# The head of an eight-core encoder block: queue order, columns carried with x, and the place of the x sums

## The chip, the cores and the metric

The kernel runs on the eight cores of one Trainium2 chip. Each core has five engines with instruction streams of their own: TensorE (PE; its weight loads are listed as PEld), VectorE (DVE), ScalarE (ACT), GpSimd (POOL) and SyncE (SP), which only issues DMAs here. They wait for each other by semaphores. ScalarE and GpSimd can issue DMAs too. The metric is the device time of the slowest core in microseconds, lower is better. The cores exchange nothing.

## The reference

One layer of a streaming encoder block over 2048 tokens of 1024 features, float32:

```
u = rms_norm(h, g_pre_mix);  z = u @ w_in     # GLU input a, b | q | k | v | gates
c = silu(layer_norm(causal_depthwise_conv(a * sigmoid(b))))   # 31 taps
y_conv = c @ w_conv_out
q, k = rope(q, positions), rope(k, positions) # angle = positions * inv_freq
y_attn = sliding_window_sink_attention(q, k, v) @ w_attn_out
h = h + rms_norm((sig(gA) * y_conv + sig(gB) * y_attn) @ w_out)
h = h + rms_norm((gelu(causal_conv3(u2 @ w_gate)) * (u2 @ w_val)) @ w_down)
h = h + (p @ w_ple) * sigmoid(h @ w_ple_gate)
```

What matters for the change is the beginning: the norm of x, the rope angles, and the GLU part of `u @ w_in`.

## The kernel before

Each core computes 256 tokens of its own and needs 128 earlier ones for attention and convolution, so x is a window of 384 columns, features on the partitions, in eight tiles of 128 features (`x_win`).

Products are made in three passes to keep float32 accuracy. A weight block is 128 partitions by 1024 numbers (eight 128x128 tiles, 512 KB). SyncE loads it into one of eight slots of `w_stage`; ScalarE (for three blocks VectorE) rounds it to `w_hi`; GpSimd writes the rest `w_lo = w_stage - w_hi` over it. In the same way ScalarE makes `u_hi` from x (scaled by the column `g_pre_mix`) and VectorE makes the rest `u_lo`. TensorE adds up hi x hi, hi x lo and lo x hi in PSUM. The root of the mean square of x is applied behind the product (`r_x`), so the products can start before the sum of the squares is known.

The GLU part has four pairs of output tiles. Pairs 1 and 2 are made together, from blocks 0 to 3: for each u tile k (eight of them) four matmuls with `u_hi` and `w_hi`, four with `u_lo`, four with `w_lo`, 96 matmuls of 288 columns in all. Each of the blocks holds the weights of two u tiles, and these blocks are rounded, and their rests made, in halves. The third pair has blocks 4 and 5 (each 16 matmuls with `w_hi`, then eight with `w_lo`), the fourth 6 and 7. `by_tile` writes these; its argument `between` puts a function behind the first block of a group.

The x sums are one matmul (`x_sums`, L931; float32, shown as two) of `ssum` with a constant matrix, which spreads the sum of the squares to all partitions. Ahead of it ScalarE squares x, and VectorE adds the squares (L1254, `x_total` L1258). Behind it come ScalarE's root (L475, L478), VectorE's `r_x`, the scaling of the pairs and, with ScalarE's sigmoid, the GLU product (L1336, `glu_done`). Pair 4 writes to the banks of pair 2's first tile and waits for the first `glu_done`.

The rope angles are begun ahead of all this: positions (384 integers) are cast to float (L1269), spread to all partitions by a matmul (L922, `spread_positions`), and VectorE makes the angle and reduces it in eight dependent steps (`angle_start` three, `angle_reduced` two, `angle_rest` three); ScalarE makes sine and cosine. TensorE's first work is a warm-up: three matmuls of a constant (L918) ahead of the spread and one behind it.

The order of the work is written by hand for each engine; within an engine it is fixed. At the start the queues hold, in this order:

- SP: the first twelve columns (gains, `inv_freq`, `sin_sign`, `half_pi`, `eps`; 6 KB), the positions, blocks 0 and 1 in halves, blocks 2, 3, 4, the other columns, blocks 5 to 7, and then block after block as slots come free.
- ACT: four loads of two x tiles each.

The lines that matter are these: L386 and L381 are SP's loads of halves and blocks, L505 ScalarE's rounding of a half, L450 that of a block, L493 `u_hi`, L1245 `u_lo`, L1209 VectorE's rounding, L425 `w_lo`, L867 the matmuls of `by_tile`.

Of the kernel before, what the change touches and what calls it, by code (L numbers as in the profile page):

```python
# [27 lines left out]
CORES = 8  # L28
# [33 lines left out]
B_GLU = 0  # L62
IN_HALVES = 2
B_QKV = B_GLU + 2 * NC
# [45 lines left out]
NCOL = sum(w for _, w in COLS.values())  # L110
EARLY = COLS["conv_w"][0]


# [11 lines left out]
def build_kernel(nc, x, p, positions, weights, columns, identity, out):  # L125
    with ExitStack() as ctx:
# [33 lines left out]

        x_win = sb("x_win", [P, KD_, W], F32)
        at = region(2 * 4 * 2 * NC * T)
# [52 lines left out]
        half_conv = sb("half_conv", [P, P], F32)  # L215
        pos_f = trig[0:1, 1]
        col = sb("col", [P, NCOL], F32)
        warm = before_ffn("warm", [P, W])
# [43 lines left out]

        def column(name, i=0):
            first, n = COLS[name]
            return col[:, first + i:first + i + 1]

# [55 lines left out]
        def sems(names):  # L322
            return [sem(name) for name in names.split()]

        gains_loaded, const_loaded, ident_loaded, pos_loaded, p_loaded, out_stored = sems(
            "gains_loaded const_loaded ident_loaded pos_loaded p_loaded out_stored")
        x_loaded = [sem(f"x_loaded_{k}") for k in range(KD_ // 2)]
        lo_half, pos_float, pos_spread = sems("lo_half pos_float pos_spread")
        half_loaded = [sem(f"half_loaded_{n}") for n in range(IN_HALVES)]
# [46 lines left out]
        @block.sync  # L376
        def _(sp):
            def load_block(n):
                if n >= SLOTS:
                    sp.wait_ge(block_done, n - SLOTS + 1)  # L380
                sp.dma_start(w_stage[:, n % SLOTS].rearrange("p k n -> p (k n)"), weights[n]).then_inc(  # L381
                    w_loaded[n % SLOTS], 16)

            def load_half(n, i):

                sp.dma_start(w_stage[:, n, 4 * i:4 * i + 4].rearrange("p k n -> p (k n)"),  # L386
                             weights[n][:, 4 * P * i:4 * P * (i + 1)]).then_inc((half_loaded[n], w_loaded[n])[i], 16)
# [6 lines left out]
            for n in range(IN_HALVES, 4):  # L394
                load_block(n)
            load_block(4)
            sp.dma_start(col[:, EARLY:], columns[:, EARLY:]).then_inc(const_loaded, 16)
            for n in range(5, SLOTS):
# [42 lines left out]
        def _(act):  # L441
# [38 lines left out]
            def warm_sine():  # L480
                copy(warmed[:, :], col[:, 0:1], ACT.Sin, scale=0.0)

# [228 lines left out]
            round_half(0, 0)  # L711
            x_tiles(0)
            round_half(0, 1)
            for k in range(1, KD_ // 2):
                x_tiles(k)
                round_half(k, 0)
                round_half(k, 1)
                if k > 1:
                    x_squares(k - 2)
            x_squares(2)  # L720
            x_squares(3)
            sines()
            warm_root()
# [119 lines left out]
        def _(pe):  # L843
# [14 lines left out]
            def by_tile(n0, banks, hi, lo, cols, hi_there, lo_there, depth=8, rests_last=False,  # L858
# [46 lines left out]
                if rests_last:  # L905
# [220 lines left out]
            pe.wait_ge(setup, SETUPS)  # L1126
            warm_up(3)
            spread_positions()
            warm_up(1)
            by_tile(B_GLU, GLU_BANK[0] + GLU_BANK[1], u_hi, u_lo, [GLU_COLS] * 4, u_hi_ready, u_lo_ready, in_halves=True)  # L1130
            x_sums()
            for j in range(2, NC):
                if j == 2:
                    pe.wait_ge(trig_ready, 2)
                else:
                    pe.wait_ge(glu_done, 1)
                by_tile(B_GLU + 2 * j, GLU_BANK[j], u_hi, u_lo, [GLU_COLS] * 2, u_hi_ready, u_lo_ready)
            for j in range(PAIRS + 2):
# [65 lines left out]
        def _(dve):  # L1204
# [66 lines left out]
            def angle_start():  # L1271
                dve.wait_ge(gains_loaded, 16)
                dve.wait_ge(pos_spread, 1)
                trig_link(V.tensor_scalar(angle[:, :], pos_rows, column("inv_freq"), None, ALU.mult))
                trig_link(V.tensor_scalar(turns, angle[:, :], float(1 / TWO_PI), MAGIC, ALU.mult, ALU.add))
# [325 lines left out]
            positions_float()  # L1601
            angle_start()
            angle_reduced()
            u_rest(0)
            u_rest(1)
            angle_rest()
            for f in range(2, KD_):
                u_rest(f)
            round_block(B_GLU + 4)
            for f in range(2, KD_):  # L1610
# [235 lines left out]

def tile_pairs(tiles):

    return np.ascontiguousarray(tiles.reshape(P, KD_ // 2, 2, -1).transpose(1, 0, 2, 3))

# [28 lines left out]
```

## Time and profile before

| | |
|---|---|
| median of 3 runs | 389.57 us (389.5 to 389.68) |
| the profiled execution | 389.38 us |
| span of its slowest core (5), first to last instruction | 387.6 us |
| spans of the other cores | 386.9 to 387.5 us |
| TensorE busy | 377.6 us, 97% of the span |
| GpSimd, ScalarE, VectorE busy | 83%, 62%, 59% |
| chain that ended last | PE 91%, DVE 3%, DMA 3%, ACT 2% |

The profile is one execution, of the slowest core where nothing else is said. Times in its rows are counted from the core's first instruction. In a timeline row the first number is the start, the second how long the row's instructions took together (xN is their number), and the bracket says how long the engine stood idle before and what ended that. "issue" is a wait for nothing that the profile shows. PEclk is TensorE's granted clock as a share of full speed.

### The profile page before, as it was taken

Reading aid. Unit: us, or ns where it says so; the run is one execution under the profiler, and the core shown is the slowest. Engines: PE = TensorE matmul, PEld = TensorE weight load, DVE = VectorE, ACT = ScalarE, POOL = GpSimd, SP = SyncE. Lnnn points to the kernel's source line nnn. Section 1 sums busy time; section 2 is a strip of 40 time slices with the busy share of each in tenths; the row PEclk is TensorE's granted clock in tenths of the full one; section 3 lists DMA queues with packets and bytes.
Section 4 is the critical chain, followed back from the end, with each engine's and each line's share of the span. In section 5 each row is a group of like instructions: output and inputs, shape, how many; then the busy total and the mean of one; then the engine's idle time right before and its main releaser. Section 6 shows DMA issues by size and latency. Waiting matters only on the chain.

```text
span 387.6 us, 7849 instructions; the slowest of 8 cores (386.9 to 387.6 us)
## 1 busy us (share of the span) xinstructions
PE 377.6 (97%) x3053; PEld 370.0 (95%) x3053; DVE 229.0 (59%) x536; ACT 238.7 (62%) x439; POOL 321.6 (83%) x300
## 2 busy tenths in 40 slices
PE   5989999999999999999999999999999999999996
PEld 2989999999899999999999999999999999999995
DVE  4878999999968642493556777755553002011942
ACT  2868594799597844783655564566665244447741
POOL 0879997489999796997569899999999897799950
PEclk9799999999999999999999999999999999999999
DMA  7993454444344655535555556555555555555211
GB/s 184 338 324 124 165 170 157 164 153 157 128 162 169 204 173 177 196 121 188 187 172 190 186 171 207 168 190 186 169 199 182 185 191 175 200 176 184 88 56 54
DMA packets 20198, 67.55 MB, mean 174 GB/s; under 512 B 2369, under 2 KB 3650, under 8 KB 20162
## 3 DMA queue, kind: packets, MB, share of 16 engines
q1 hardware_dynamic: 18434, 64.44, 49.7%
q10 hardware_dynamic: 1728, 2.62, 2.3%
q8 instruction: 24, 0.39, 0.4%
q14 instruction: 12, 0.10, 0.1%
HBM read 66.00 MB, written 1.05 MB: 173 GB/s over the span
## 4 chain that ended last, share of the span: by engine, by line
PE 91%; DVE 3%; DMA 3%; ACT 2%; issue 1%; SPq 0%; DVEq 0%
PE ps L867 20%; PE ps L851 18%; PE ps L852 17%; PE ps L855 17%; PE ps L1119 3%; PE ps L1120 3%; PE ps L1118 3%; DMA w_stage<-in_weights 3%; PE ps L1066 1%; PE ps L1061 1%; PE ps L1045 1%; PE ps L1039 1%; PE ps L1038 1%; PE ps L1062 1%; DVE u_lo L1245 1%; ACT w_hi L505 1%
## 5 line engine op out<-in xcount | busy, mean ns | idle before, releaser
L425 POOL TENSOR_TENSOR w_lo<-w_stage,w_hi 128x512 fp32r<-128x512 f32 (+1 forms) x294 | 319.6, 1126 | 51.2 <-ACT w_hi L450 39.8
L450 ACT ACTIVATE w_hi<-w_stage 128x1024 fp32r<-128x1024 f32 x113 | 114.8, 1052 | 34.7 <-PE ps L867 18.4
L852 PE MATMUL ps<-y_lo,w_hi 128*128 128x258 f32 (+1 forms) x384 | 94.0, 283 | 0.0
L851 PE MATMUL ps<-y_hi,w_hi 128*128 128x258 f32 (+1 forms) x384 | 93.9, 282 | 0.0
L851 PEld LDWEIGHTS ps<-y_hi,w_hi 128*128 128x128 f32 x384 | 72.8, 190 | 0.0
L852 PEld LDWEIGHTS ps<-y_lo,w_hi 128*128 128x128 f32 x384 | 72.4, 188 | 0.0
L855 PE MATMUL ps<-y_hi,w_lo 128*128 128x258 f32 (+1 forms) x384 | 53.5, 281 | 0.0
L855 PEld LDWEIGHTS ps<-y_hi,w_lo 128*128 128x128 f32 x384 | 49.2, 189 | 0.0
L1314 DVE SCALAR_TENSOR_TENSOR ps<-conv_in,col,ps 128x258 f32<-128x258 f32 x116 | 48.5, 483 | 0.3
L851 PE MATMUL ps<-u_hi,w_hi 128*128 128x258 f32 (+1 forms) x176 | 45.4, 292 | 0.0
L852 PE MATMUL ps<-u_lo,w_hi 128*128 128x258 f32 (+1 forms) x176 | 44.4, 286 | 0.0
L851 PEld LDWEIGHTS ps<-u_hi,w_hi 128*128 128x128 f32 x176 | 33.1, 188 | 1.3 <-issue 1.0
L852 PEld LDWEIGHTS ps<-u_lo,w_hi 128*128 128x128 f32 x176 | 33.1, 188 | 0.0
L1489 DVE COPY acc<-ps 128x256 f32<-128x256 f32 x7 | 2.9, 420 | 43.6 <-PE ps L867 27.6
L1552 DVE SCALAR_TENSOR_TENSOR g_conv<-ps,col,g_conv 128x256 f32<-128x256 f32 x22 | 10.6, 484 | 26.0 <-ACT g_conv L673 26.0
L855 PE MATMUL ps<-u_hi,w_lo 128*128 128x258 f32 (+1 forms) x176 | 25.4, 286 | 0.0
L1119 PE MATMUL ps<-f_lo,w_hi 128*128 128x256 f32 x88 | 24.8, 281 | 0.0
L1120 PE MATMUL ps<-f_hi,w_lo 128*128 128x256 f32 x88 | 24.7, 281 | 0.0
L1118 PE MATMUL ps<-f_hi,w_hi 128*128 128x256 f32 x88 | 24.6, 280 | 0.0
L855 PEld LDWEIGHTS ps<-u_hi,w_lo 128*128 128x128 f32 x176 | 23.2, 188 | 0.0
L676 ACT ACTIVATE g_act<-g_conv 128x256 f32<-128x256 f32 x22 | 9.2, 419 | 22.5 <-DVE g_conv L1555 22.5
L867 PE MATMUL ps<-u_hi,w_hi 128*128 128x288 f32 x64 | 13.8, 320 | 3.5 <-ACT u_hi L493 3.5
(234 smaller groups left out, 709.8 us busy)
## 6 DMA issues: line engine op xcount, KB each, us to landing
w_stage<-in_weights SPq DMA_DIRECT2D x120, 512.0 KB, 4.4
x_win<-in_x ACTq DMA_DIRECT2D x4, 384.0 KB, 7.5
w_stage<-in_weights SPq DMA_DIRECT2D x4, 256.0 KB, 10.7
out_h<-x_win ACTq DMA_DIRECT2D x8, 128.0 KB, 1.9
p_feat<-in_p SPq DMA_DIRECT2D x1, 256.0 KB, 14.3
col<-in_columns SPq DMA_DIRECT2D x1, 130.0 KB, 12.2
ident<-in_identity SPq DMA_DIRECT2D x1, 64.0 KB, 14.4
col<-in_columns SPq DMA_DIRECT2D x1, 6.0 KB, 2.2
```

The costliest lines, as they stand in the source:

```text
L425: last = nc.gpsimd.tensor_tensor(w_lo[:, slot, part], w_stage[:, slot, part], w_hi[:, slot, part].bitcast(F32), ALU.subtract)
L450: copy(w_hi[:, n % SLOTS], w_stage[:, n % SLOTS], ACT.Copy).then_inc(hi_ready["act"], 1)
L676: copy(g_act[:, t % 2], g_conv[:, t % 2], ACT.Gelu_apprx_tanh).then_inc(gelu_ready, 1)
L851: nc.tensor.matmul(to, w_hi[:, slot, k], hi[:, k, cols], start=(k == 0), stop=False)
L852: nc.tensor.matmul(to, w_hi[:, slot, k], lo[:, k, cols], start=False, stop=False)
L855: last = nc.tensor.matmul(to, w_lo[:, slot, k], hi[:, k, cols], start=False, stop=(k == 7))
L867: return nc.tensor.matmul(bank(banks[o], width), w[:, (n0 + i) % SLOTS, k % per_block * n + o], x[:, k, cols[o]], start=start, stop=stop)
L1118: nc.tensor.matmul(to, w_hi[:, slot, at % 8], f_hi[:, k], start=(k == 0), stop=False)
L1119: nc.tensor.matmul(to, w_hi[:, slot, at % 8], f_lo[:, k], start=False, stop=False)
L1120: last = nc.tensor.matmul(to, w_lo[:, slot, at % 8], f_hi[:, k], start=False, stop=(k == NF - 1))
L1314: V.scalar_tensor_tensor(dst, src, column("conv_w", t + j * TAPS), old, ALU.mult, ALU.add).then_inc(conv_tap, 1)
L1552: V.scalar_tensor_tensor(g_conv[:, n], gate[:, 1:1 + OWN], column("ffn_w", FTAPS * t + 1), g_conv[:, n], ALU.mult, ALU.add).then_inc(tap1_ ...
```

## The change

- SP's queue: the first columns and the positions are taken out, so that block 0's first half is its first load. Blocks 0 to 2 (not 0 and 1) come in halves, then 3, 4, 5, the other columns, 6, 7.
- The twelve columns travel in the rows of the first x load: x's tiles lie behind a head of 64 numbers (`x_all`), and `column` reads them there. The wait for `gains_loaded` is gone; who reads `g_pre_mix` has waited for x already.
- Positions, and `inv_freq` as a small tensor of its own (128 x 2), are loaded through GpSimd's queue, ahead of its first `w_lo`.
- Warm-up: two matmuls instead of three ahead of the spread, one behind it as before.
- VectorE: `u_lo` of tiles 0 and 1 stand behind `angle_start` instead of behind `angle_reduced`, tiles 2 to 5 behind that, and `angle_rest` ahead of tiles 6 and 7. It no longer rounds block 4.
- ScalarE: the first half of block k is rounded ahead of the x tiles 2k and 2k+1, squares are moved between, and block 4 is rounded behind the last squares.
- The x sums stand in the third pair, between block 4's 16 matmuls with `w_hi` and its eight with `w_lo`; `between` is now called there.

```
-IN_HALVES = 2
+IN_HALVES = 3
-BY_DVE = B_GLU + 4, B_CV + 1, B_CV + 2
+BY_DVE = B_CV + 1, B_CV + 2
...
-        x_win = sb("x_win", [P, KD_, W], F32)
+        x_all = sb("x_all", [P, HEAD + KD_ * W], F32)
+        x_head = x_all[:, 0:HEAD]
+        x_win = x_all[:, HEAD:].rearrange("p (k n) -> p k n", n=W)
...
-            sp.dma_start(col[:, 0:EARLY], columns[:, 0:EARLY]).then_inc(gains_loaded, 16)
-            sp.dma_start(pos_i[:, :], positions[0:1, :]).then_inc(pos_loaded, 16)
...
+            pool.dma_start(pos_i[:, :], positions[0:1, :]).then_inc(pos_loaded, 16)
+            pool.dma_start(inv_freq[:, :], columns[:, COLS["inv_freq"][0]:COLS["inv_freq"][0] + 2]).then_inc(inv_loaded, 16)
...
-                act.dma_start(x_win[:, 2 * k:2 * k + 2], x[k]).then_inc(x_loaded[k], 16)
+                if k == 0:
+                    act.dma_start(x_all[:, 0:HEAD + 2 * W], x[0]).then_inc(x_loaded[0], 16)
+                else:
+                    act.dma_start(x_all[:, HEAD + 2 * k * W:HEAD + 2 * (k + 1) * W], x[k][:, HEAD:]).then_inc(x_loaded[k], 16)
...
-            act.wait_ge(gains_loaded, 16)
             warm_sine()
...
+                    if i == 0 and between is not None:
+                        between()
                     if not (rests_last or in_halves):
                         rests(i)
-                    if i == 0 and between is not None:
-                        between()
...
-            warm_up(3)
+            warm_up(2)
             spread_positions()
             warm_up(1)
             by_tile(B_GLU, GLU_BANK[0] + GLU_BANK[1], u_hi, u_lo, [GLU_COLS] * 4, u_hi_ready, u_lo_ready, in_halves=True)
-            x_sums()
```

VectorE from the cast of the positions on, with what each row waits for (`trig` and `angle` are the angles, `u_lo` the rests of u). Before:

```order
L1269 CAST trig<-pos_i 1x384 [waits pos_loaded]
L1274 TENSOR_SCALAR angle<-ps,col 128x384 [waits pos_spread,gains_loaded]
L1275 TENSOR_SCALAR ps<-angle 128x384 [waits trig_step]
L1276 TENSOR_SCALAR ps<-ps 128x384 [waits trig_step]
L1280 SCALAR_TENSOR_TENSOR trig<-ps,angle 128x384 [waits trig_step]
L1281 SCALAR_TENSOR_TENSOR trig<-ps,trig 128x384 [waits trig_step]
L1245 SCALAR_TENSOR_TENSOR u_lo<-x_win,col,u_hi 128x384 [waits u_hi_ready,trig_step]
L1245 SCALAR_TENSOR_TENSOR u_lo<-x_win,col,u_hi 128x384 [waits u_hi_ready]
L1285 SCALAR_TENSOR_TENSOR ps<-ps,trig 128x384
L1286 TENSOR_SCALAR trig<-ps 128x384 [waits trig_step]
```

After:

```order
L1272 CAST trig<-pos_i 1x384 [waits pos_loaded]
L1277 TENSOR_SCALAR angle<-ps,inv_freq 128x384 [waits pos_spread,inv_loaded]
L1278 TENSOR_SCALAR ps<-angle 128x384 [waits trig_step]
L1279 TENSOR_SCALAR ps<-ps 128x384 [waits trig_step]
L1248 SCALAR_TENSOR_TENSOR u_lo<-x_all,u_hi 128x384 [waits u_hi_ready,trig_step]
L1248 SCALAR_TENSOR_TENSOR u_lo<-x_all,u_hi 128x384 [waits u_hi_ready]
L1283 SCALAR_TENSOR_TENSOR trig<-ps,angle 128x384
L1284 SCALAR_TENSOR_TENSOR trig<-ps,trig 128x384 [waits trig_step]
L1248 SCALAR_TENSOR_TENSOR u_lo<-x_all,u_hi 128x384 [waits u_hi_ready,trig_step]
L1248 SCALAR_TENSOR_TENSOR u_lo<-x_all,u_hi 128x384 [waits u_hi_ready] x3
```

Two links of the angles (L1280, L1281 before, L1283, L1284 after) moved from ahead of the first two `u_lo` to behind them.

TensorE at the end of the first group and the start of the third pair (`ssum` is the sum of the squares of x, `w_lo` the rests of the weights). Before:

```order
L867 MATMUL ps<-u_lo,w_hi 128x288 x4
L867 MATMUL ps<-u_hi,w_lo 128x288 x4
L931 MATMUL ps<-ssum,half_d 128x384
L867 MATMUL ps<-u_hi,w_hi 128x288 x2
L867 MATMUL ps<-u_lo,w_hi 128x288 x2
```

After:

```order
L870 MATMUL ps<-u_hi,w_hi 128x288 x2
L870 MATMUL ps<-u_lo,w_hi 128x288 x2
L934 MATMUL ps<-ssum,half_d 128x384
L870 MATMUL ps<-u_hi,w_lo 128x288 x8
L870 MATMUL ps<-u_hi,w_hi 128x288 x2
```

The matmul with `ssum` moved from behind the first group's last four matmuls to behind block 4's 16 with `w_hi`, ahead of its eight with `w_lo`.

ScalarE from the last x tiles to the first sigmoid (`glu_sg`). Before:

```order
L505 ACTIVATE w_hi<-w_stage 128x512 [waits w_loaded_3] x2
L513 ACTIVATE x_sq<-x_win 128x768 x3
L529 ACTIVATE sin_t<-trig,col 128x384 [waits trig_ready]
L531 ACTIVATE cos_t<-trig,col 128x384 [waits trig_ready]
L484 ACT_TABLE_LOAD
L484 ACTIVATE warmed<-half_d 128x1
L475 ACTIVATE r_row<-ps,col 128x384 [waits sums_ready]
L478 ACTIVATE r_sq<-r_row 128x384 [waits row_root]
L450 ACTIVATE w_hi<-w_stage 128x1024 [waits w_loaded_5]
L519 ACT_TABLE_LOAD
L519 ACTIVATE glu_sg<-ps 128x288 [waits glu_scaled]
```

After:

```order
L512 ACTIVATE w_hi<-w_stage 128x512 [waits w_loaded_3]
L520 ACTIVATE x_sq<-x_all 128x768 x2
L454 ACTIVATE w_hi<-w_stage 128x1024 [waits w_loaded_4]
L536 ACTIVATE sin_t<-trig,x_all 128x384 [waits trig_ready]
L538 ACTIVATE cos_t<-trig,x_all 128x384 [waits trig_ready]
L488 ACT_TABLE_LOAD
L488 ACTIVATE warmed<-half_d 128x1
L479 ACTIVATE r_row<-ps,x_all 128x384 [waits sums_ready]
L482 ACTIVATE r_sq<-r_row 128x384 [waits row_root]
L454 ACTIVATE w_hi<-w_stage 128x1024 [waits w_loaded_5]
L526 ACT_TABLE_LOAD
L526 ACTIVATE glu_sg<-ps 128x288 [waits glu_scaled]
```

Block 4's rounding (it waits for `w_loaded_4`) is new ahead of the sines; block 5's (`w_loaded_5`) stands behind the root, which waits for `sums_ready`, in both.

## Rows read from the trace of the kernel before

**Rows 1.** Cores view: span and mean granted clock of the slowest core.

```profile
core 5: 387.6 us, clock 0.990
```

**Rows 2.** Chain of waits, core 5, first 50 us: start, us, what.

```profile
21.55 1.71 DVE w_hi L1209
...
26.09 0.57 DVE ssum L1258
```

**Rows 3.** Timeline of core 5, 14 to 45 us: start, us, engine, line, operation, [idle <-releaser].

```profile
26.69 0.91 PE L931 MATMUL ps<-ssum,half_d 128*128 128x384 f32 x2 [1.13 <-DVE ssum L1258]
...
27.64 0.58 ACT L475 ACTIVATE r_row<-ps,col 128x384 f32<-128x384 f32 x1 [3.01 <-PE ps L931]
...
28.69 1.05 ACT L450 ACTIVATE w_hi<-w_stage 128x1024 fp32r<-128x1024 f32 x1
...
31.56 0.46 DVE L1336 TENSOR_TENSOR conv_in<-ps,glu_sg 128x288 f32<-128x288 f32 x1 [0.61 <-ACT glu_sg L519]
...
33.71 0.32 PEld L867 LDWEIGHTS ps<-u_hi,w_hi 128*128 128x128 f32 x2
```

**Rows 4.** Timeline of core 1, TensorE.

```profile
1.59 4.21 PE L918 MATMUL ps<-warm,half_d 128*128 128x384 f32 x6 [1.59 <-DVE ones_row L1599]
5.73 1.64 PE L922 MATMUL ps<-trig,ones_row 1*128 1x384 f32 x2
...
11.21 1.33 PE L867 MATMUL ps<-u_lo,w_hi 128*128 128x288 f32 x4 [1.28 <-DVE u_lo L1245]
...
16.17 1.16 PE L867 MATMUL ps<-u_hi,w_hi 128*128 128x288 f32 x4
17.13 0.74 PE L867 MATMUL ps<-u_lo,w_hi 128*128 128x288 f32 x4
...
25.71 0.69 PE L867 MATMUL ps<-u_hi,w_lo 128*128 128x288 f32 x4
26.24 0.81 PE L931 MATMUL ps<-ssum,half_d 128*128 128x384 f32 x2
```

**Rows 5.** Timeline of core 5, first 14 us.

```profile
0.74 0.37 SPq L389 DMA_DIRECT2D col<-in_columns  x1
...
1.17 0.41 SPq L390 DMA_DIRECT2D pos_i<-in_positions  x1
...
1.63 2.22 SPq L386 DMA_DIRECT2D w_stage<-in_weights  x4
...
3.69 0.35 DVE L1269 CAST trig<-pos_i 1x384 f32<-1x384 int32 x1 [2.01 <-DMA pos_i<-in_positions]
...
9.07 0.63 ACT L505 ACTIVATE w_hi<-w_stage 128x512 fp32r<-128x512 f32 x1 [4.57 <-DMA w_stage<-in_weights]
...
11.45 1.16 PE L867 MATMUL ps<-u_lo,w_hi 128*128 128x288 f32 x4
```

**Rows 6.** DMA queues of core 5, 2 to 4 us (q1 is SP's, q10 ScalarE's): packets, MB.

```profile
q10 hardware_dynamic: 190, 0.53, 114.0%
q1 hardware_dynamic: 68, 0.00, 2.9%
```

**Rows 7.** DMA queues of core 5, 4 to 6 us.

```profile
q1 hardware_dynamic: 32, 0.07, 22.9%
```

**Rows 8.** Timeline of core 1, VectorE.

```profile
1.51 0.17 DVE L1600 MEMSET half_conv<- 128x128 f32 x1
...
7.50 0.62 DVE L1274 TENSOR_SCALAR angle<-ps,col 128x384 f32<-128x384 f32 x1 [2.65 <-PE ps L922]
...
10.53 1.15 DVE L1245 SCALAR_TENSOR_TENSOR u_lo<-x_win,col,u_hi 128x384 fp32r<-128x384 f32 x2
```

**Rows 9.** Line 1245 on core 5: durations in ns, min/median/max.

```profile
L1245 DVE SCALAR_TENSOR_TENSOR u_lo<-x_win,col,u_hi x8: 617/1084/1650, 10.3 to 19.9; 128x384 fp32r<-128x384 f32 x8
```

**Rows 10.** Timeline of core 5, GpSimd, 20 to 34 us.

```profile
29.81 5.22 POOL L425 TENSOR_TENSOR w_lo<-w_stage,w_hi 128x512 fp32r<-128x512 f32 x4 [2.93 <-ACT w_hi L450]
```

**Rows 11.** Stretches of core 5: busy us of each engine, then PEclk, DMA.

```profile
26.00:27.00 1.00, 0.31 (x1) 0.30 (x2) 0.61 (x2) 0.00 (x0) 0.88 (x1) 1.00 0.84 311
```

More of the change, by code:

```diff
@@ L111 @@
 EARLY = COLS["conv_w"][0]
+HEAD = 64
 X, LN, POST, PRE, PF = range(5)
@@ L216, in build_kernel @@
         pos_f = trig[0:1, 1]
+        inv_freq = sb("inv_freq", [P, 2], F32)
         col = sb("col", [P, NCOL], F32)
@@ L264, in column @@
             first, n = COLS[name]
-            return col[:, first + i:first + i + 1]
+            return (x_head if first < EARLY else col)[:, first + i:first + i + 1]
         def column_range(name):
@@ L393, in _ @@
                 load_half(n, 1)
-            for n in range(IN_HALVES, 4):
+            for n in range(IN_HALVES, 6):
                 load_block(n)
-            load_block(4)
             sp.dma_start(col[:, EARLY:], columns[:, EARLY:]).then_inc(const_loaded, 16)
-            for n in range(5, SLOTS):
+            for n in range(6, SLOTS):
                 load_block(n)
@@ L708, in _ @@
             act.wait_ge(setup, SETUPS)
-            act.wait_ge(gains_loaded, 16)
             warm_sine()
[L711 to L714, printed above, removed]
+            for k in range(KD_ // 2):
+                round_half(k, 0)
                 x_tiles(k)
-                round_half(k, 0)
                 round_half(k, 1)
-                if k > 1:
-                    x_squares(k - 2)
-            x_squares(2)
+                if k != 1:
+                    x_squares(max(k - 1, 0))
             x_squares(3)
+            round_blocks(B_GLU + 5)
             sines()
@@ L1136, in _ @@
                     pe.wait_ge(glu_done, 1)
-                by_tile(B_GLU + 2 * j, GLU_BANK[j], u_hi, u_lo, [GLU_COLS] * 2, u_hi_ready, u_lo_ready)
+                by_tile(B_GLU + 2 * j, GLU_BANK[j], u_hi, u_lo, [GLU_COLS] * 2, u_hi_ready, u_lo_ready,
+                        between=x_sums if j == 2 else None)
             for j in range(PAIRS + 2):
@@ L1271, in angle_start @@
             def angle_start():
-                dve.wait_ge(gains_loaded, 16)
+                dve.wait_ge(inv_loaded, 16)
                 dve.wait_ge(pos_spread, 1)
-                trig_link(V.tensor_scalar(angle[:, :], pos_rows, column("inv_freq"), None, ALU.mult))
+                trig_link(V.tensor_scalar(angle[:, :], pos_rows, inv_freq[:, 0:1], None, ALU.mult))
                 trig_link(V.tensor_scalar(turns, angle[:, :], float(1 / TWO_PI), MAGIC, ALU.mult, ALU.add))
@@ L1602, in _ @@
             angle_start()
+            for f in range(2):
+                u_rest(f)
             angle_reduced()
-            u_rest(0)
-            u_rest(1)
+            for f in range(2, 6):
+                u_rest(f)
             angle_rest()
-            for f in range(2, KD_):
+            for f in range(6, KD_):
                 u_rest(f)
-            round_block(B_GLU + 4)
             for f in range(2, KD_):
@@ L1844, in features_first, with tile_pairs @@
     return np.ascontiguousarray(rows.reshape(len(rows), -1, P).transpose(2, 1, 0))
-def tile_pairs(tiles):
-    return np.ascontiguousarray(tiles.reshape(P, KD_ // 2, 2, -1).transpose(1, 0, 2, 3))
+def tile_pairs(tiles, columns):
+    pairs = tiles.reshape(P, KD_ // 2, 2 * W).transpose(1, 0, 2)
+    head = np.zeros((KD_ // 2, P, HEAD), np.float32)
+    head[:, :, 0:EARLY] = columns[:, 0:EARLY]
+    return np.ascontiguousarray(np.concatenate([head, pairs], axis=2))
 def kernel(x, p, positions, g_pre_mix, w_in, conv_dw_w, conv_dw_b, conv_ln_g, conv_ln_b, w_conv_out, attn_sinks,
@@ L1860 @@
     identity = np.eye(P, dtype=np.float32)
+    gains = [column_array(core, *(n[k][0] for k in ("g_pre_mix", "conv_dw_w", "conv_dw_b", "conv_ln_g", "conv_ln_b",
+                                                    "g_post_mix", "g_pre_ffn", "ffn_dw_w", "ffn_dw_b",
+                                                    "g_post_ffn", "attn_sinks"))) for core in range(CORES)]
     cores = [{
-        "x": tile_pairs(features_first(window(n["x"][0], core))),
+        "x": tile_pairs(features_first(window(n["x"][0], core)), gains[core]),
         "p": features_first(n["p"][0, 0][core * OWN:(core + 1) * OWN]),
@@ L1865 @@
         "weights": weights,
-        "columns": column_array(core, *(n[k][0] for k in ("g_pre_mix", "conv_dw_w", "conv_dw_b", "conv_ln_g", "conv_ln_b",
-                                                          "g_post_mix", "g_pre_ffn", "ffn_dw_w", "ffn_dw_b",
-                                                          "g_post_ffn", "attn_sinks"))),
+        "columns": gains[core],
         "identity": identity,
```

8 lines of the change are left out of this document (4 added, 4 removed).

## The prediction

> **What bounds the kernel now.** I read the cores first [rows 1]: they share nothing, and the slowest, core 5, sets the time; its span is 387.6 us, and the profiled run took 389.38, so 1.8 us lie around the span. The page gives TensorE 97% of the span, so the gain can only be where it is idle or at its lower clock, which is the first 30 us. The chain of waits shows that place [rows 2]: VectorE's u_lo, then its rounding of block 4 (1.71 us), then the running sums of x, and only then the x-sums matmul at 26.69, for which TensorE had been idle 1.13 us [rows 3]. From there TensorE runs to the end without a break worth naming: 387.6 - 26.69 = 360.9 us. On core 1 it is 387.0 - 26.24 = 360.8 with no idle time before that matmul [rows 4]. So the span is the start of the x-sums matmul plus a constant, and what has to be predicted is that start and the few us behind it.
>
> Ahead of it stands one group of 96 matmuls (blocks 0 to 3, twelve for each of eight u tiles). Its first four wait for w_hi and u_hi; the next four for u_lo of tile 0, which is ready at 11.45 on core 5 [rows 5] and 11.21 on core 1 [rows 4]. There are two causes. On core 5 the first weights, issued at 1.63, land only at about 9.05: ScalarE, idle for them, rounds at 9.07 [rows 5]. Their queue moved 0.00 MB between 2 and 4 us and 0.07 MB between 4 and 6 [rows 6, 7]. On core 1 u_lo itself came last, 1.28 us after TensorE was ready for it [rows 4]: VectorE does five links of the sines' chain (7.50 to 10.53) before the first u_lo [rows 8], and that chain starts behind three warm-up matmul pairs and the positions' spread [rows 4].
>
> **The clock.** Four matmuls take 17.13 - 16.17 = 0.96 us start to start on core 1, and later 26.24 - 25.71 = 0.53 [rows 4], the two levels of 1.2 and 2.4 GHz; the change falls at about 17.1, 6 us after the dense work began. So the 92 matmuls behind the first u_lo take 26.24 - 11.21 = 15.03 us on core 1, and on core 5, which the x sums held up, about 26.69 - 1.13 - 11.45 = 14.1 [rows 3, 5]. So the clock rose earlier there, and it may differ from core to core and from run to run; the slowest of eight is taken at core 1's 15.03.
>
> **The change part by part.**
>
> SP's queue: the columns (0.37 us of issue) and positions leave it, so the first weights are issued at 0.74 instead of 1.63 [rows 5], and nothing stands ahead of them in their queue. Sure are 0.9 us, a landing at 8.2; the 2 to 4 us in which the queue moved nothing [rows 6] say up to 4, a landing at 5. I take 3.5 to 4, since x, which headed its own queue, moved 0.53 MB in those 2 us [rows 6]. Then w_hi and u_hi of tile 0 are ready by 7; with 0.9 alone u_hi would be there at 9.3 (rival E). The third block in halves and ScalarE's order (a half block ahead of the x tiles) cost no instruction beyond three squares moved; weights and x tiles then run ahead of TensorE, which needs a new half only every 1.6 us at full clock, 2.9 at half.
>
> Warm-up, two pairs instead of three: six instructions took 4.21 [rows 4], so two pairs end at 1.59 + 2.8 = 4.4. The spread follows at once if the positions are there. From spread to the first link of the chain core 1 needs 7.50 - 5.73 = 1.77 [rows 4, 8]: 6.17. Five links took 10.53 - 7.50 = 3.03, so the three that still stand ahead of u_lo take 1.82: 7.99. One u_lo takes 0.62 alone and 1.08 to 1.65 beside GpSimd's w_lo [rows 9]; I take 0.8, mostly alone. The second four matmuls start at **8.8** instead of 11.2 to 11.45.
>
> The group: 8.8 + 15.03 = 23.8 at the slowest core, 22.9 at one whose clock rises as core 5's did.
>
> The x sums: they no longer stand behind the group but behind 16 matmuls of the third pair, 4 x 0.53 = 2.1 us [rows 4]. That is **26.0** at the slowest core, against 26.69. VectorE must have x_total by then: without the rounding of block 4 its chain, which ended at 26.09 + 0.57, ends at 26.66 - 1.71 = 24.9 at the latest [rows 2], and earlier with earlier u_hi, so it holds up only cores whose clock rose early. The rounding goes to ScalarE (1.05 us), which idles 3.0 us before the root [rows 3]; this costs nothing.
>
> What follows is the price. Block 5 is still rounded by ScalarE behind the root of the x sums: its w_hi ends at 28.69 + 1.05 = 29.74, which is 3.05 us after the sums' start [rows 3]. Before, TensorE had 24 matmuls of block 4 to do in that time. Now 16 of them are already done, so it does the eight that are left and stands idle for about 1.5 us. Then 16 matmuls (to 5.18), GpSimd's two pieces of w_lo (29.81 + 2 x 5.22 / 4 = 32.42, so 5.73 [rows 10]), and eight matmuls (1.07): the fourth pair starts **6.80** after the sums, against 33.71 - 26.69 = 7.02 [rows 3]. The first GLU product, which the fourth pair's banks also wait for, is done at 31.56 + 0.46, 5.33 after, and is not last. So of the move of the sums hardly anything is left: the 2.1 us of cover are given back as idle time behind them.
>
> Sum: 26.69 - 26.0 + 7.02 - 6.80 = 0.9 us. On the profiled run 389.38 - 0.9 = 388.5; the median, 0.19 above it, goes from 389.57 to **388.6**. Bounds: with the clock rising early on all cores, the sums start at 24.9 less what the u tiles gain, some 24.5, so 2.2 + 0.2 = 2.4 less, 387.2.
>
> Positions and inv_freq through GpSimd's queue: no row shows a DMA issued there. On SP the positions took 1.17 to about 3.66, 2.5 us [rows 5]; from 0.7 that is 3.2, and nothing is gained below 4.0 since the spread waits for the warm-up. The other end is the first weights' 7.4 us [rows 5], landing at 8.1, which would move the spread from 4.4 to 8.5. I take 3.5 to 4.0, nearest to the positions' own row, so no cost. If it is later, the warm-up pair, the group's first matmuls and VectorE's u_lo all stand behind it in their queues, and the cost is 1 us for each us.
>
> A rule speaks against this part. The rows show VectorE and GpSimd holding each other up on SBUF: u_lo takes 617 ns or 1650 [rows 9]. The Trainium skill (SBUF — State Buffer, section SBUF: two separate sides) says that a DMA issued from GpSimd's queue has its descriptors written by GpSimd's cores, which wait while VectorE has the port they share. By that rule VectorE's memsets, the last of which ends at 1.68 [rows 8], could hold the positions' descriptors back by up to 1 us: they would land at 4.2 to 5.0 instead of 3.2 to 4.0, and the sum would come out at 388.8 to 389.6 instead of 388.6. By the rows alone there is no such delay; none shows a DMA from that queue.
>
> **The rivals.**
> (B) *The positions come late.* The place is the spread on TensorE; price 1 us per us beyond 4.0. It takes the whole gain at 4.9, and from 5.7 on the kernel is slower by over 0.2% (0.8 us, about what a measurement of this kernel can tell from no change): at 6.0, 389.57 + 1.1 = 390.7. For it: two new small transfers, inv_freq of 128 rows of 8 bytes, compete with two full queues instead of one. Against: the positions' own row, 2.5 us behind x and a column transfer of 128 rows [rows 5].
> (C) *The clock rises early everywhere*, since the warm-up pair, the first four matmuls and the rest follow closely: then VectorE's x_total is last, 387.2 to 387.7. Against: some 0.6 us of idle time stay ahead of the first u_lo (8.8 against 7.2 + 0.96 for the matmuls before it), and all eight cores must do so.
> (D) *The clock falls in the third pair*: 1.5 us idle behind the sums and 0.5 ahead of block 5's w_lo. Before, 1.1 us of idle time left it at 1.00 [rows 11]. Each us spent at half costs 0.45 (0.53 against 0.96 [rows 4]); 3 us of it, half of what core 1 spent so, would cost 1.35: 390.0.
> (E) *The early head brings nothing*: the first weights land no earlier than 8 because the bandwidth at the start is what limits. Then u_hi at 9.3 and its four matmuls (0.96) put the second four at 10.2, 1.4 us later than my 8.8, but only on the cores whose weights come last, and core 5's clock rose early: 389.1 to 390.0, so about 389.6.
>
> **How the numbers follow.** Forecast 388.6 (388.2 to 389.0, by when the clock rises): 0.45. B: 0.25, of it 0.17 slower and 0.08 near no change. C: 0.15. E: 0.10. D: 0.05. Faster by over 0.2% is C and two thirds of the forecast: 0.46. Slower is D and most of B: 0.22. Between: 0.32. The range leaves out the earliest third of C and the later half of B: 387.4 to 390.4.
>
> **What would show it.** The second four matmuls of the group at 8.6 to 9.0 on all cores, the first half of block 0 rounded by 7; the spread at 4.4. The x-sums matmul between 24.5 and 26.0, on the slowest core without a wait for x_total. A new idle time of about 1.5 us before block 5's first matmul, put down to ScalarE's w_hi, and the fourth pair 6.8 us behind the sums. After that, 360.9 - 0.2 us to the end as before. I am wrong if the spread waits for the positions well beyond 4.4, if the first weights still land at 8, or if the clock is seen at half behind 18 us.

## The result, and the profile after

The changed kernel takes **394.09 us** (median of four runs, 393.71 to 394.57) against 389.62 for the kernel before on the same chip: ratio 1.0113, 95% interval 1.0100 to 1.0126. It is 4.5 us slower where 0.9 us faster was forecast, and outside the range.

| | before | after, predicted | after, measured |
|---|---|---|---|
| profiled run | 389.38 | 388.5 | 393.76 |
| span of the slowest core | 387.6 (core 5) | 386.7 | 391.8 (core 6) |
| first half of block 0 rounded at | 9.07 | by 7 | 6.24 |
| positions spread at | 5.11 to 5.73 | 4.4 | 9.86 |
| second four matmuls of the group at | 11.2 to 11.45 | 8.8 | 14.58 |
| x-sums matmul at | 26.69 | 26.0 | 31.24 |
| fourth pair behind it | 7.02 | 6.80 | 6.65 |
| from the x sums to the end | 360.9 | 360.7 | 360.6 |

The cores view of after (core, span, mean granted clock):

```profile
core 1: 391.0 us, clock 1.000
...
core 6: 391.8 us, clock 1.000
```

The chain of waits of core 6, its first 35 us (start, us, what), which answers to [rows 2]. It no longer begins with u_lo and the rounding of block 4, but with a transfer of 1 KB:

```profile
1.28 0.64 POOL pos_i L410
1.91 10.12 DMA inv_freq<-in_columns
...
12.06 0.63 DVE angle L1277
...
14.58 16.83 PE ps L870 x108
31.41 0.66 PE ps L934 x2
```

The DMA issues that start in the first 14 us of core 6 (queue, count, KB each, median us from issue to landing). The two small transfers on GpSimd's queue take 8 and 10 us:

```profile
x_all<-in_x ACTq DMA_DIRECT2D x1, 416.0 KB, 6.1
...
pos_i<-in_positions POOLq DMA_DIRECT2D x1, 1.5 KB, 8.2
inv_freq<-in_columns POOLq DMA_DIRECT2D x1, 1.0 KB, 10.1
```

The timeline of core 6 (start, us, engine, line, operation, idle time before it and what ended it), which answers to [rows 3 to 5, 8]:

```profile
1.28 0.64 POOL L410 DMA_DIRECT2D pos_i<-in_positions  x1 [0.83 <-POOLq L1880]
...
1.91 0.57 POOL L411 DMA_DIRECT2D inv_freq<-in_columns  x1
...
6.24 0.63 ACT L512 ACTIVATE w_hi<-w_stage 128x512 fp32r<-128x512 f32 x1 [1.46 <-DMA w_stage<-in_weights]
6.88 1.12 ACT L497 ACTIVATE u_hi<-x_all 128x384 fp32r<-128x384 f32 x2
...
9.46 0.35 DVE L1272 CAST trig<-pos_i 1x384 f32<-1x384 int32 x1 [7.78 <-DMA pos_i<-in_positions]
...
9.86 1.64 PE L925 MATMUL ps<-trig,ones_row 1*128 1x384 f32 x2 [5.34 <-DVE trig L1272]
...
12.06 0.62 DVE L1277 TENSOR_SCALAR angle<-ps,inv_freq 128x384 f32<-128x384 f32 x1 [2.25 <-DMA inv_freq<-in_columns]
...
14.58 1.33 PE L870 MATMUL ps<-u_lo,w_hi 128*128 128x288 f32 x4 [0.53 <-DVE u_lo L1248]
...
31.24 0.81 PE L934 MATMUL ps<-ssum,half_d 128*128 128x384 f32 x2
...
34.22 0.54 PE L870 MATMUL ps<-u_hi,w_hi 128*128 128x288 f32 x2 [1.11 <-ACT w_hi L454]
...
36.84 1.34 PE L870 MATMUL ps<-u_hi,w_lo 128*128 128x288 f32 x8 [0.22 <-POOL w_lo L429]
```

Weights and x did come early: ScalarE rounds at 6.24 and u_hi starts at 6.88. But TensorE stands idle for 5.34 us ahead of the spread, VectorE for 7.78 ahead of the cast and, behind it, another 2.25. The first 1.8 of these are the spread itself; the last 0.4 are for inv_freq, which came last on three of the eight cores. The 5.2 us by which the x sums start later than forecast is what the run lost; behind them everything is near the forecast, with 1.11 us idle ahead of block 5 (1.34 on the weight loads).

### The profile page after: what moved, and what is told of

Same layout as the page of the kernel before. It is cut to its first block, busy times and chain, and to the rows that moved or that the text cites. A ratio compares the mean times of both kernels' runs of the same rounds, so it can differ in the third digit from the quotient of the medians.

```text
span 391.8 us, 7846 instructions; the slowest of 8 cores (389.4 to 391.8 us)
## 1 busy us (share of the span) xinstructions
PE 379.2 (97%) x3051; PEld 370.7 (95%) x3051; DVE 226.3 (58%) x535; ACT 239.8 (61%) x440; POOL 323.0 (82%) x302
## 4 chain that ended last, share of the span: by engine, by line
PE 93%; DMA 3%; DVE 2%; POOL 1%; ACT 1%; issue 0%; DVEq 0%; POOLq 0%
PE ps L870 23%; PE ps L854 18%; PE ps L855 17%; PE ps L858 17%; PE ps L1122 3%; PE ps L1123 3%; PE ps L1121 3%; DMA inv_freq<-in_columns 3%; PE ps L1069 1%; PE ps L1064 1%; PE ps L1048 1%; PE ps L1042 1%; PE ps L1041 1%; PE ps L1065 1%; POOL w_lo L429 1%; PE ps L969 1%
## 5 line engine op out<-in xcount | busy, mean ns | idle before, releaser
L1555 DVE SCALAR_TENSOR_TENSOR g_conv<-ps,col,g_conv 128x256 f32<-128x256 f32 x22 | 10.6, 484 | 26.0 <-ACT g_conv L680 26.0
L858 PE MATMUL ps<-u_hi,w_lo 128*128 128x258 f32 (+1 forms) x176 | 25.4, 286 | 0.0
L680 ACT ACTIVATE g_conv<-ps,col 128x256 f32<-128x256 f32 x22 | 12.3, 558 | 7.4 <-DVE ps L1553 7.4
## 6 DMA issues: line engine op xcount, KB each, us to landing
w_stage<-in_weights SPq DMA_DIRECT2D x6, 256.0 KB, 12.3
```

The costliest lines, as they stand in the source:

```text
L680: copy(g_conv[:, t % 2], ps[:, up_bank(t)[0], REACH:T], ACT.Identity, bias=column("ffn_b", t), scale=column("ffn_w", FTAPS * t + 2)).then_ ...
L858: last = nc.tensor.matmul(to, w_lo[:, slot, k], hi[:, k, cols], start=False, stop=(k == 7))
L1555: V.scalar_tensor_tensor(g_conv[:, n], gate[:, 1:1 + OWN], column("ffn_w", FTAPS * t + 1), g_conv[:, n], ALU.mult, ALU.add).then_inc(tap1_ ...
```

## Experiments

Ratios are to the kernel before on the same chip, with 95% intervals; 0.1% is 0.39 us. Each variant is called by the label in its heading. Theories: (1) the positions' and inv_freq's way through GpSimd's queue is the loss, because their packets wait beside two full queues (1a) or because that way is slow by itself (2); (3) the loss lies elsewhere. More were formed on the way.

### e1: both small transfers at the head of SP's queue

```
# gpsimd: the two lines removed
+ sp.dma_start(pos_i, positions) ; sp.dma_start(inv_freq, columns[...])
  for n in range(IN_HALVES): load_half(n, 0); load_half(n, 1)
```

> Positions and inv_freq issued at the head of SP's queue instead of GpSimd's; nothing else differs from the changed kernel. Theory 1 (the two small transfers land late because of GpSimd's queue, and that is the whole loss): the positions land at 3.5 to 4.5 us, inv_freq by 5, the second four matmuls of the first group start at 9 to 10 us instead of 14.6, the x sums at 26 to 27, and the time is 388.5 to 390. Theory 3 (the loss lies elsewhere: weights and x share the bandwidth of the start, or the moved x sums cost): the second four matmuls still start behind 12 us and the time stays at 392 or above.

Ratio 1.0037 (1.0022 to 1.0051). Three quarters of a per cent come back, so the queue of the small transfers was most of the loss. But the second four matmuls start at 11.2 on the slowest core, not at 9 to 10, and 0.4% stay: on that core the first weights land only at 8.8.

### e2: the small transfers alone on the DMA engines

```
+ sp.wait_ge(inv_loaded, 16)    # ahead of the first weights
+ act.wait_ge(inv_loaded, 16)   # ahead of x
```

> The changed kernel with SP's and ScalarE's first loads waiting until inv_freq has landed, so the two transfers on GpSimd's queue have the DMA engines to themselves; VectorE's memsets stay where they were. Theory 1a (their packets wait behind those of two full queues): they land 2 to 3 us after their issue, by 5 us. Theory 2 (the way through GpSimd is slow by itself, its descriptors being held back or the transfer cut into many packets): they land 5 to 8 us after issue as in the changed kernel. The time itself is 5 to 8 us above the changed kernel's or, where the loads start at 5, some 3 to 5 above, and tells nothing.

One execution; core 6, timeline:

```profile
1.28 0.64 POOL L411 DMA_DIRECT2D pos_i<-in_positions  x1 [0.83 <-POOLq L1882]
...
1.51 0.17 DVE L1605 MEMSET half_conv<- 128x128 f32 x1
...
3.29 0.35 DVE L1274 CAST trig<-pos_i 1x384 f32<-1x384 int32 x1 [1.61 <-DMA pos_i<-in_positions]
3.89 3.31 SPq L391 DMA_DIRECT2D w_stage<-in_weights  x6
```

With empty engines the positions are there 2.0 us after their issue (1.28 to 3.29) and inv_freq too (1.92 to 3.89), on all eight cores. Theory 2 falls, 1a stands: it is the company of the two queues that takes the other 6 to 8 us. The memsets ran as in the changed kernel, so they are not what held the transfers back. The Trainium skill (SBUF — State Buffer, section SBUF: two separate sides) has GpSimd's descriptor writing wait for VectorE's hold of the shared port; a delay of that kind can be no more than a part of these 2.0 us.

What the company costs can be set beside another of its rules. On core 6 of after, from 7 to 10 us, 166 packets of ScalarE's queue took 51.8% of 16 engines' 3 us, 0.15 us each, and 148 of SP's 30.1%, 0.10 each. The Trainium skill (DMA: Bandwidth & Descriptors, section Queues, rings and completion order) says that a DMA engine goes round its queues and drains a whole packet of typically 9 to 17 descriptors from one before it turns to the next. If what the trace counts are those descriptors, one turn of both queues takes 9 to 17 times 0.25, 2.3 to 4.3 us (an estimate from that page's figure). The delay that the company makes, 8.2 less 2.0 us, is one and a half to nearly three such turns, more than the one turn that a transfer ready to go would wait by that rule. On core 6 GpSimd's queue moved no packet at all before 7.0 us. Whether its descriptors were written late or lay waiting is not shown, and no run here shows the turns, so how the company delays it stays open.

Although all loads start 3.1 us later here, this one execution took 393.14 us, no more than the changed kernel: its early head had brought nothing while the positions were late.

### e3: the kernel before, its positions alone moved to GpSimd's queue

```
- sp.dma_start(pos_i, positions)
+ pool.dma_start(pos_i, positions)
```

> The kernel before with its positions alone moved to GpSimd's queue; inv_freq stays in the column transfer on SP's queue. Theory 1: the positions land at 7 to 9.5 us instead of 3.6 to 4.5, the spread moves from 5.7 to 8 to 10, the second four matmuls from 11.2 to 13 to 14, and the time rises by 1.5 to 3 us, to 391 to 392.5. Theory 3: no change, 389.6, or slightly faster since the first weights are issued 0.4 us earlier.

Ratio 1.0087 (1.0074 to 1.0100), 3.4 us slower: a little over what was expected. Core 5, timeline:

```profile
1.26 0.64 POOL L407 DMA_DIRECT2D pos_i<-in_positions  x1 [0.81 <-POOLq L1871]
...
8.70 0.79 DVE L1269 CAST trig<-pos_i 1x384 f32<-1x384 int32 x1 [7.01 <-DMA pos_i<-in_positions]
```

This one line, alone on the kernel before, loses three quarters of what the whole change loses: VectorE has the positions at 8.70 against 3.69 in [rows 5].

### e4: both at the head of ScalarE's queue

```
# gpsimd: the two lines removed
+ act.dma_start(pos_i, positions) ; act.dma_start(inv_freq, columns[...])
  for k in range(KD_ // 2): load_x(k)
```

> Positions and inv_freq issued at the head of ScalarE's queue, ahead of x, instead of GpSimd's. Theory 1: they land at 3.5 to 5 us, x 0.9 us later than in the changed kernel, the first weights as there; second four matmuls at 9 to 10.5 us, time 388.5 to 390.5, within 0.5 of the variant on SP's queue. Theory 3: 392 or above.

Ratio 1.0035 (1.0023 to 1.0047), the same as e1, but the second four matmuls come later than expected, at 11.1 to 12.3. The reason is in the DMA queues from 1 to 4 us (q1 is SP's, q10 ScalarE's; packets, MB, share). First e1, core 3, then e4, core 6:

```profile
q10 hardware_dynamic: 205, 0.61, 67.2%
q1 hardware_dynamic: 138, 0.00, 2.7%
```

```profile
q1 hardware_dynamic: 287, 0.53, 60.1%
q10 hardware_dynamic: 97, 0.00, 1.9%
```

The queue that inv_freq heads moves nothing but small packets in these 3 us, whichever queue it is, and the other takes the engines: in e1 x's first rows land at 4.7 and the weights at 8.8, in e4 the weights at 3.7 and x at 10.4. That is the picture of [rows 6], where the early columns, 128 rows as well, head SP's queue.

### e5: positions alone on SP's queue, inv_freq read from x's first rows

```
# gpsimd: the two lines removed
+ sp.dma_start(pos_i, positions)           # ahead of the weights
- dve.wait_ge(inv_loaded, 16) ; ... inv_freq[:, 0:1]
+ dve.wait_ge(x_loaded[0], 16) ; ... column("inv_freq")
```

> The changed kernel with nothing on GpSimd's queue: the positions (one packet of 1.5 KB) head SP's queue, and inv_freq is read from the columns that ride in x's first rows anyway. Theory 4, from the two variants with inv_freq on SP's and on ScalarE's queue: what stalls a queue is a transfer of 128 packets of a few bytes, since behind inv_freq the queue moved 0.00 MB from 1 to 4 us and its first large piece landed at 8.8 (SP) or 10.4 (ScalarE). Then here the positions land by 3, the first weights at 5 to 7 and x's first rows at 5 to 7, the second four matmuls start at 9 to 9.7 instead of 11.2 to 12.3, and the time is 388.3 to 389.3. Theory 5 (any transfer ahead in a queue costs it this much): first weights at 8 or later, second four at 11 or later, 390.5 as with inv_freq.

Theory 4 holds: first weights at 5.8 to 7.6, x's first rows at 3.9 to 5.4, the second four matmuls at 8.7 to 10.0. DMA queues of core 7, 1 to 4 us, both moving:

```profile
q10 hardware_dynamic: 137, 0.42, 48.7%
q1 hardware_dynamic: 52, 0.10, 13.0%
```

But the time is not the forecast: ratio 1.0015 (1.0005 to 1.0024). On the slowest core, 7, TensorE starts the second four at 8.73 and yet the x sums at 27.33:

```profile
13.31 0.63 ACT L511 ACTIVATE w_hi<-w_stage 128x512 fp32r<-128x512 f32 x1 [1.82 <-DMA w_stage<-in_weights]
13.85 1.10 ACT L496 ACTIVATE u_hi<-x_all 128x384 fp32r<-128x384 f32 x2
...
14.59 0.77 PE L869 MATMUL ps<-u_hi,w_hi 128*128 128x288 f32 x4 [1.56 <-ACT u_hi L496]
...
19.31 1.11 ACT L496 ACTIVATE u_hi<-x_all 128x384 fp32r<-128x384 f32 x2
...
26.72 0.55 DVE L1260 TENSOR_TENSOR ssum<-ssum,ps 128x384 f32<-128x384 f32 x1
...
27.33 0.91 PE L933 MATMUL ps<-ssum,half_d 128*128 128x384 f32 x2
```

(The row at 26.72 is x_total.) Two things are late. ScalarE waits for the third half block with the second pair of x tiles, landed at 7.4, behind it in its order, and TensorE waits for the u_hi of those tiles: 1.56 us here, 0.99 to 1.56 on four of the eight cores. And the last u_hi stands at 19.31, so VectorE's x_total ends at 27.27, where the forecast had 24.9 at the latest; but TensorE, late itself, waits only some 0.05 us for it.

### e6: e5 with block 5 rounded ahead of the root

```
- round_blocks(B_GLU + 5) ; sines()
+ round_blocks(B_GLU + 6) ; sines()
```

> As the variant with the positions alone on SP's queue, and ScalarE rounds block 5 ahead of the sines and the root of the x sums instead of behind the root. If TensorE's idle 1.1 us ahead of block 5 (and 0.2 ahead of its w_lo) is a loss of its own, it goes: the fourth pair starts 5.4 us after the x sums (the first GLU product, 5.33, is then last) instead of 6.65, and the time is 1.0 to 1.3 us below that variant's. If the GLU chain or GpSimd's w_lo is as late anyway: within 0.3 us of it.

Ratio 1.0000 (0.9991 to 1.0010): 0.6 us below e5, less than the 1.0 to 1.3 expected. On core 0 the idle time ahead of block 5 is gone, and from the x sums to the first matmul of the attention blocks it is 25.79 to 38.01 = 12.2 us against 26.68 to 39.95 = 13.3 in e5; from there to the end it is 0.4 us more. That is taken back at one place, on every core: TensorE now reaches a group of the attention blocks before VectorE has written `q_block` (the rotated queries) and waits for it, where e5's TensorE came late enough. e6, core 0, weight loads:

```profile
53.87 0.19 PEld L853 LDWEIGHTS ps<-u_hi,w_hi 128*128 128x128 f32 x1 [0.32 <-DVE q_block L1365]
```

### e7 and e8: the x sums back behind the first group

```
# e7: on e5; e8: on e6
  by_tile(B_GLU, ..., in_halves=True)
+ x_sums()
- between=x_sums if j == 2 else None
```

> As the variant with the positions alone on SP's queue, and the x sums stand behind the first group again, as before the change. My prediction had the move worth 0.2 us of shorter work behind the sums and the covered wait. From the variant on SP's queue (x_total ends 0 to 0.5 us behind the group, idle time of 1.3 us behind the moved sums): without the move the wait for x_total is 0 to 0.9 and the 1.3 us are gone, so 0.4 to 1.3 us faster than that variant. If the moved sums are worth what they were put there for: 0.5 us or more slower.

> Both: positions alone on SP's queue, block 5 rounded ahead of the root, the x sums behind the first group. The root and the rounding of block 5 are both ahead of what needs them: 48 matmuls (6.4 us) cover the first GLU product (5.33). Expected 1.3 to 1.7 us below the variant with the positions alone on SP's queue, and below the kernel before by 0.8 to 2 us (387.2 to 388.4). If the wait for x_total grows as much as the idle time shrinks: no better than the variant with the sums back alone.

Both expectations fell: 1.0040 (1.0027 to 1.0054) and 1.0040 (1.0026 to 1.0054), 1.0 us slower than e5 and 1.6 than e6. The group now ends ahead of x_total, and on seven of eight cores TensorE stands idle for it, 1.0 to 2.0 us. By itself this costs nothing: seven cores of e7 span 386.1 to 387.9 us, the cores of e5 386.6 to 387.9. What is slow is the one core on which the granted clock fell behind the idle time. e7, core 4, by stretches (busy us of each engine, then PEclk, DMA share, GB/s):

```profile
24.00:27.00 3.00, 0.97 (x6) 0.60 (x6) 2.46 (x6) 0.70 (x2) 1.48 (x2) 1.00 1.00 320
27.00:28.00 1.00, 1.00 (x7) 0.87 (x6) 0.00 (x0) 0.50 (x1) 0.00 (x0) 0.88 0.89 324
28.00:29.00 1.00, 1.00 (x6) 1.00 (x5) 0.23 (x1) 0.97 (x3) 0.00 (x0) 0.50 0.91 356
29.00:30.00 1.00, 1.00 (x6) 1.00 (x5) 0.93 (x3) 0.98 (x2) 0.34 (x1) 0.50 0.42 172
...
31.00:32.00 1.00, 1.00 (x8) 1.00 (x8) 0.56 (x2) 1.00 (x2) 1.00 (x1) 0.91 0.00 0
```

Its x sums start at 26.55 after 2.03 us idle; the clock goes to half (1.2 GHz) between 27.8 and 31.2, and from the sums to the end the core takes 362.4 us where the others take 360.8 to 361.0. Cores 3 and 5 were idle as long (2.03 and 2.01) and kept the full clock. In e8 it is core 6, idle for 2.02 us, at half from 26.7 to 29.6: 388.9 us, the others 385.8 to 387.8. So the move of the x sums is worth something because the 16 matmuls in front of them leave no such idle time, and not because the wait costs its own length. In the other executions behind the two ratios the slowest core takes 389.1 to 389.4 us, at a mean clock of 0.995 or 0.996 each time; that it fell at the same place there is not shown.

### e9: e6 with ScalarE's order of the kernel before

```
  round_half(0, 0); x_tiles(0); round_half(0, 1)
  for k in range(1, KD_ // 2):
+     x_tiles(k)
      round_half(k, 0)
-     x_tiles(k)
      round_half(k, 1)
-     if k != 1: x_squares(max(k - 1, 0))
+     if k > 1: x_squares(k - 2)
+ x_squares(2)
```

> The variant with the positions alone on SP's queue and block 5 rounded early, with ScalarE's order of the kernel before: from the second pair of x tiles on, x ahead of the half block that it is multiplied with, and the squares two pairs behind. Theory 6 (the order of the change makes ScalarE wait for the third half of weights, which lands at 12.4 to 13.3, with x tiles that landed at 7 to 8 queued behind it, and puts squares ahead of later x tiles, so that the last two u_hi stand at 19.3 instead of 17.6 and x_total at 27): x_total ends 0.5 to 1.5 us earlier, the x sums start at 25 to 26.3 on all cores, and the time is 0.4 to 1.2 us below that variant's (389.5), 388.3 to 389.1. If only the landing of the weights counts (they land as late as before): within 0.2 of it.

Ratio **0.9974** (0.9963 to 0.9985): 1.0 us below e6, as theory 6 expected. x_total ends at 24.0 to 25.6 (24.3 to 27.2 in e6) and the x sums start at 25.9 to 26.7 (25.4 to 28.0). But x_total had not held TensorE up in e6 by more than some 0.06 us either. What is gone is TensorE's wait for u_hi inside the group, 0.2 to 1.3 us on seven cores of e6 and none here; waits for half blocks of weights stay, up to 1.4 us (core 0).

### e10 and e11: one part of the change on the kernel before

```
# e10
- BY_DVE = B_GLU + 4, B_CV + 1, B_CV + 2
+ BY_DVE = B_CV + 1, B_CV + 2          # ScalarE rounds block 4 ahead of the sines
# e11: e10, x sums behind 16 matmuls of the third pair, block 5 ahead of the root
```

> The kernel before with one part of the change alone: block 4 rounded by ScalarE ahead of the sines, not by VectorE ahead of the running sums of x. By the rows of before VectorE's chain, which ended at 26.66 and was last on five cores, loses 1.7 us; the group's end is then last, at 25.5 to 26.2, and the slowest core gains 0.4 to 0.6: 388.8 to 389.2. If ScalarE's sines and table load, pushed back 1.05, come behind the sums, nothing is gained or up to 0.5 lost.

> The kernel before with its own head (columns and positions on SP's queue, three warm-up pairs, two blocks in halves, ScalarE's order) and the change's middle: block 4 by ScalarE, the x sums behind 16 matmuls of the third pair; and block 5 rounded ahead of the root, as in the best variant so far. If the early head of the change is worth the 2 us that it starts earlier: 1 to 2 us slower than the variant with both (389.0 to 389.5), so 390.5 to 391. If the start was absorbed by the stream of weights and x (the third half lands at 12.4 to 13.3 with either head): within 0.4 us of that variant. The sums at 27.4 to 28.3, without a wait for x_total, and the fourth pair 5.4 us behind them.

e10: ratio **0.9970** (0.9958 to 0.9982), 1.2 us faster, about twice what was expected; the x sums start at 25.1 to 26.0 and no core waits for x_total. e11: 1.0013 (1.0005 to 1.0022). It differs from e9 by the head alone (queues, warm-up, halves, VectorE's first links), and is 1.5 us slower: the early head is worth that once its positions are early and ScalarE's order doesn't give it back. Without the early head, 16 matmuls ahead of the x sums cover nothing (x_total ends at 24.1 to 25.0, the sums start at 27.1 to 28.3) and only put off the root.

### e12: the changed kernel with the two steps repaired

```
# e5, and ScalarE's order as in e9; block 5 stays behind the root
```

> The changed kernel with the two steps repaired that the runs so far name, and nothing else: the positions alone at the head of SP's queue, and ScalarE's order of the kernel before (x ahead of the half block that it is multiplied with from the second pair on). Block 5 stays behind the root. If these two are the whole of what the prediction missed, the time is what it forecast: x sums at 25.9 to 26.7 without a wait for x_total, 1.1 us idle ahead of block 5, fourth pair 6.65 us behind the sums, 388.4 to 389.1 (the variant with block 5 early, 388.39, plus 0.6). If there is a third loss: 389.5 or above.

Ratio **0.9987** (0.9978 to 0.9995), median 388.92 us. The forecast was 388.6 (388.2 to 389.0). Its slowest core, 1:

```profile
10.99 0.63 ACT L511 ACTIVATE w_hi<-w_stage 128x512 fp32r<-128x512 f32 x1 [3.31 <-DMA w_stage<-in_weights]
...
11.67 1.33 PE L873 MATMUL ps<-u_hi,w_hi 128*128 128x288 f32 x4 [0.65 <-ACT w_hi L511]
...
24.47 0.56 DVE L1264 TENSOR_TENSOR ssum<-ssum,ps 128x384 f32<-128x384 f32 x1
...
26.94 0.81 PE L937 MATMUL ps<-ssum,half_d 128*128 128x384 f32 x2
...
29.92 0.53 PE L873 MATMUL ps<-u_hi,w_hi 128*128 128x288 f32 x2 [1.11 <-ACT w_hi L453]
```

x_total is ready 1.9 us ahead of the x sums; what is left is a wait of TensorE for the second half block (0.65 us), which ScalarE could round only at 10.99.

## Why the prediction was wrong

**The step that failed** is the landing of the positions and inv_freq through GpSimd's queue. It was bounded by 3.2 and 8.1, "nearest to the positions' own row, so no cost". They were in VectorE's hands at 9.46 and 12.06, beyond the upper end. The row that I took was the wrong neighbour twice: on SP's queue the positions were one packet that started ahead of any weights, and in e2 GpSimd's way is no slower than that. What counts is what else is queued at the DMA engines at that moment, and the change itself fills both other queues first. Rival B named the competition with two full queues, the place and the price: 1 us for each us beyond 4.0 gives 388.6 + 5.5 = 394.1 for 9.46, and 394.09 was measured. The price is of the right size, but that it meets this closely is luck: the x sums came 5.2 us later, the group took 14.5 us and not 15.03, and inv_freq came 2.6 us behind the positions, which was not in the rival and adds 0.4 us (the first link starts at 12.06; 1.77 behind the spread, as in [rows 4, 8], is 11.6). On core 0 the positions are 1.09 us earlier than on core 6, and the x sums 2.35. The size that the rival took (6.0, 390.7) and its chance (0.25) were too low. (Two sums of the prediction are off by 0.1: 389.57 - 0.91 is 388.7, and 388.6 + 2.0 is 390.6; nothing hangs on either.)

**A second step failed unseen**, and e5 brings it out: that ScalarE's new order "cost no instruction beyond three squares moved", and with it that weights and x tiles "run ahead of TensorE" and x_total is there at 24.9 at the latest. Counting instructions was not enough: in the new order a wait for weights stands ahead of x tiles that are already there, and squares ahead of later x tiles. e6 against e9, and e5 against e12, show about 1.0 us each. It is paid in TensorE's wait for u_hi inside the group; x_total, late by up to 2.4 us against the forecast in e5, held TensorE up by 0.06 us at most. The runs do not separate the moved wait from the moved squares. In the changed kernel itself the step is covered, since TensorE is later still: core 6 has no wait inside its group, and x_total is ready 3.1 us ahead of the sums.

**A term was too large**: with both repaired, e12 gains 0.5 us (0.2 to 0.9), not 0.9. The second four matmuls start at 8.73 on its slowest core (8.8 forecast), but the 92 matmuls behind take 26.94 - 2.13 - 8.73 = 16.1 us, not 15.03: "weights and x tiles then run ahead of TensorE" still doesn't hold for the second and third half block, which land at 9 to 13 us.

**What held**: the constant from the x sums to the end (360.6 for 360.7); first weights rounded at 6.24, and at 4.86 to 6.83 on all cores (by 7); the group at 14.5 us (15.03); the x sums 2.13 us behind it; the idle time ahead of block 5 (1.1 to 1.3 for 1.5) and the fourth pair at 6.65 (6.80). Rival D did not happen in the profiled execution of the changed kernel: the granted clock is 1.00 through the third pair on all cores. It happens in e7 and e8, on one core each, behind 2.0 us of idle time. Rival E is refuted by those first weights, and by e11 against e9. Rival C is refuted by the pace: on core 6 four matmuls take 0.96 us up to 19.5 and 0.53 behind, and in e12, where the head is as forecast, the pace rises at 9.4 and 10.6 on two cores and at 15.2 to 17.1 on six. The granted clock reads 1.00 at both paces on core 6, as on core 1 of before, so there the prediction's two levels show in the pace alone; on core 5 of before it reads 0.50 until 14.7, where the pace rises too.

Together: the way of the positions and inv_freq through GpSimd's queue cost 1.0% (after against e5), ScalarE's order 0.3% (e5 against e12); without the two, the change is a gain of 0.1%, with block 5 ahead of the root as well 0.26%. The smallest part of it, block 4 on ScalarE, gives 0.30% by itself on the kernel before.

## What to carry to other kernels

A small transfer on an idle-looking queue was not free here while two other queues were full, so send what the first dependent step needs ahead of the bulk, and as one long row rather than 128 short ones. When an engine's order changes, list for each moved instruction which wait now stands ahead of work that is ready; a count of instructions shows nothing of it. A wait that another engine's lateness covers costs nothing until that lateness is repaired. And take a part that shortens the last-ending chain for itself: the rounding of one block, moved to another engine, did as much here as a repaired restructuring.

## What was not expected of the hardware

A transfer of 128 rows of a few bytes at the head of a queue holds up what follows by far more than its 1 KB. From 1 to 4 us the queue with inv_freq at its head moved 0.00 or 0.01 MB on every core of e1 and e4, while the other moved 0.46 to 0.63; with the positions alone at its head, SP's queue moved 0.08 to 0.20 (e5). It is not stopped all that time: on core 3 of e1 124 of the small packets pass from 3.25 to 3.75 us and the weights follow from 4.25, where they start at 3.25 on core 7 of e5. The first weights are then rounded at 7.4 to 9.5 us (e1) instead of 5.9 to 7.6 (e5), and the first x tiles land at 9.3 to 10.4 (e4, issued 0.95 us later) instead of 3.9 to 5.4 (e5). Why so few bytes cost so much is not shown.

The positions, 1.5 KB in one row, cost little there: from SP's queue they were in VectorE's hands at 2.1 to 3.1 us (e1) and 2.0 to 2.6 (e5). The same 1.5 KB from GpSimd's queue took 1.8 to 2.0 us with empty engines (e2), and with two full queues 6.8 to 8.2 in the changed kernel and 5.6 to 7.5 in e3.

Idle times of the same length did not treat all cores alike: behind 2.0 us without a matmul the granted clock fell to half on one core of e7 and stayed at full on two.
